# The first two tiles of a hybrid encoder layer: a second DMA queue, high parts on VectorE, filling products on TensorE, and low-weight products inside the sweep

## The chip, the cores and the metric

The kernel runs on one core of a Trainium2 chip. The metric is the device time of one execution in microseconds (us), as the median of several runs. The engines are TensorE (PE; its weight loads are PEld), VectorE (DVE), ScalarE (ACT), GpSimd (POOL) and SyncE (SP), which here only starts DMAs.

## The reference

One inference step of a hybrid streaming layer, for a prompt of 1024 frames and a running stream of 32 frames, which the kernel treats together as T = 1056 columns. Only the first product matters here: z = rmsnorm(x) @ w_in.

```python
D_MODEL = 1024; SEQ = 1024; DEC_SEQ = 32
SSM_WIDTH = D_MODEL // 2; POOL_WIDTH = D_MODEL // 2
IN_WIDTH = SSM_WIDTH + POOL_WIDTH + 2 * D_MODEL

n = rmsnorm(h, g_mix[l])
z = n @ w_in[l]
u_ssm = z[..., :SSM_WIDTH]                      # tiles 0 to 3 of the kernel
u_pool = z[..., SSM_WIDTH:SSM_WIDTH + POOL_WIDTH]
gate_ssm, gate_pool = ...                       # the other 16 tiles of z
a_out = ssm_branch(u_ssm, ...); p_out = pool_branch(u_pool, ...)
h = h + (sigmoid(gate_ssm) * a_out + sigmoid(gate_pool) * p_out) @ w_out[l]
n2 = rmsnorm(h, g_ffn[l])
h = h + (silu(n2 @ w_ffn_gate[l]) * (n2 @ w_ffn_up[l])) @ w_ffn_down[l]
y = rmsnorm(h, g_final)
```

## The kernel before

Everything is float32, and each product is made of three products of rounded parts: a value v is split into a high part (v rounded to the matmul's input type fp32r, by a copy) and a low part (v minus its high part). A product of weights w and data x is then w_hi·x_hi + w_hi·x_lo + w_lo·x_hi, added up in PSUM. x stands turned in memory (`x_turned`, channels in the partitions), in 8 channel blocks k of 128 x 1056. A "slab" holds the 8 blocks of 128 x 128 weights of one output tile, and there are two slab buffers (`stage`, `w_hi`, `w_lo`, slot 0 and 1). One output tile of 128 x 1056 takes three PSUM banks of 352 columns (BLK), so one pass (one k, one kind of product, one tile) is 3 matmuls, and a whole tile is 8 x 3 x 3 = 72 matmuls. Bank group a holds even tiles, group b odd ones.

The order of the work is written out by hand, engine by engine; nothing is scheduled by a planner. Each engine runs its own list, and semaphores join them.

Tiles 0 and 1 (the head) are made together while x still arrives. SP starts the DMAs in this order: gains, x block 0, the first half (k = 0 to 3) of slab 0 and of slab 1, x blocks 1 and 2, the two second halves (`second_in`), x blocks 3 to 7, then the rest. ACT scales and rounds each x block (`take_hi(k)`, x_hi) and rounds the slab halves (`half(s, h)`, w_hi). DVE makes x_lo from xs, gains and x_hi. POOL makes w_lo for whole slabs (`lo`) once ACT has both halves (`hi_ready`). PE (L588 to L604) sweeps over k: w_hi·x_hi for both tiles (6 matmuls), then w_hi·x_lo for both tiles (6). Behind the sweep come the low-weight products w_lo·x_hi: 8 passes for tile 0 (24 matmuls), `tile_done` 1, then 8 for tile 1 (24), `tile_done` 2.

Tile 2 uses slot 0 again. Its slab's rounding on ACT (`split(2, ...)`) waits for `tile_done` 1, since it overwrites w_hi; POOL's w_lo of it waits for ACT; and PE starts tile 2 when that w_lo is there (`lo_ready` 3) and bank group a has been copied out (`raw_u(0)`, `evac_done` 1). The same for tile 3 behind `tile_done` 2. The ACT list goes on from there: split(2), raw_u(0), two squares of x for the norm, split(3), raw_u(1), a sine, more squares. DVE's list waits for that sine, and the row of inverse roots, which PE needs behind tile 3, ends this list.

## Time and profile before

| what | value |
|---|---|
| time of the kernel before, median of 3 runs | 1288.75 us (1285.69 to 1288.85) |
| the profiled execution: time, span | 1285.04 us, 1283.2 us |
| PE busy in the span | 1244.1 us (97%) |
| first matmul of the head starts | 7.15 us |
| tile 2 starts on PE | 33.82 us |

Times in the profile are counted from the span's start. A row of the timeline gives the start, the time from the start of the first to the end of the last instruction of the row, the engine, the source line, the operation, what it writes and reads, its shape and the count; in square brackets stands how long the engine was idle before it and what ended that. Matmuls overlap, so their pace is read from the starts of successive rows, not from one duration. [...]

### The profile page before, as it was taken

The page shows a single profiled execution, that of the slowest core. Times are in us where ns is not written, and L with a number is a line of the kernel's source. Part 1 is how long each engine was busy: PE and PEld are TensorE (multiplying, and loading weights), DVE is VectorE, ACT ScalarE, POOL GpSimd, SP SyncE. Part 2 cuts the span into 40 slices and gives each one's busy share as a digit, 9 for nine tenths or more (in the row PEclk, how much of TensorE's full clock was granted, in tenths as well). Part 3 has the DMA queues.
Part 4 walks back from the last instruction along what each step waited for, and adds up shares of the span by engine and source line. Part 5 has one row for each costly group of instructions (what it writes and reads, how often), then busy time and mean ns, then how long its engine had stood idle before and what let it go on. Part 6 is the DMA issues. An engine that isn't in the chain of part 4 may idle for free.

```text
span 1283.2 us, 20999 instructions
## 1 busy us (share of the span) xinstructions
PE 1244.1 (97%) x8670; PEld 1234.3 (96%) x8670; DVE 691.7 (54%) x827; ACT 408.8 (32%) x585; POOL 555.7 (43%) x336
## 2 busy tenths in 40 slices
PE   7999999999999999997999999999999999999997
PEld 7999899999999999996999999999999999999997
DVE  6795598828455633267844343434343444343455
ACT  5622311415122223212542323242324242424431
POOL 2212121211212244416884746474747474747731
PEclk9999999999999999998999999999999999999998
DMA  9369512154254431112112121212121212021103
GB/s 321 100 140 170 130 60 86 34 124 156 78 175 150 169 115 33 50 34 66 33 41 59 44 57 35 66 34 66 34 66 34 66 34 66 34 66 34 66 13 123
DMA packets 126290, 104.73 MB, mean 82 GB/s; under 512 B 9569, under 2 KB 112097, under 8 KB 126209
## 3 DMA queue, kind: packets, MB, share of 16 engines
q1 hardware_dynamic: 125056, 103.46, 27.9%
q8 instruction: 67, 1.10, 0.3%
q10 hardware_dynamic: 1152, 0.06, 0.1%
q14 instruction: 15, 0.11, 0.0%
HBM read 82.80 MB, written 17.43 MB: 78 GB/s over the span
## 4 chain that ended last, share of the span: by engine, by line
PE 48%; DVE 3%; POOL 2%; issue 1%; ACT 0%; POOLq 0%; DVEq 0%; ACTq 0%
PE psum L753 29%; PE psum L789 14%; PE psum L825 3%; POOL w_lo L1319 1%; PE psum L740 1%; DVE f_lo L1383 1%; DVE low_a L1383 1%; PE psum L841 0%; DVE hT L1383 0%; POOL sum L1326 0%; DVE gs L1383 0%; DVE f_u L1383 0%; PE psum L852 0%; DVE hT L1914 0%; DVE raw_a L1383 0%
## 5 line engine op out<-in xcount | busy, mean ns | idle before, releaser
L1278 POOL TENSOR_TENSOR w_lo<-stage,w_hi 128x1024 fp32r<-128x1024 f32 (+1 forms) x50 | 122.7, 2454 | 425.1 <-ACT w_hi L887 413.9
L753 PE MATMUL psum<-op_hi,w_hi 128*128 128x264 f32 x1120 | 228.4, 285 | 4.6 <-POOL w_lo L1319 2.8
L753 PE MATMUL psum<-op_hi,w_lo 128*128 128x264 f32 x1120 | 226.4, 283 | 0.0
L1383 DVE TENSOR_TENSOR hT<-psum,hT 128x1056 f32<-128x1056 f32 (+2 forms) x104 | 113.0, 1087 | 152.3 <-PE psum L789 80.8
L753 PEld LDWEIGHTS psum<-op_hi,w_hi 128*128 128x128 f32 x1120 | 173.4, 189 | 5.3 <-POOL w_lo L1319 3.2
L753 PEld LDWEIGHTS psum<-op_hi,w_lo 128*128 128x128 f32 x1120 | 174.0, 189 | 0.0
L566 PE MATMUL psum<-x_hi,w_hi 128*128 128x352 f32 x720 | 155.1, 324 | 3.2 <-DVE UP L1383 2.7
L566 PE MATMUL psum<-x_hi,w_lo 128*128 128x352 f32 x720 | 154.3, 323 | 0.0
L566 PE MATMUL psum<-x_lo,w_hi 128*128 128x352 f32 x720 | 154.3, 323 | 0.0
L753 PE MATMUL psum<-low_a,w_hi 128*128 128x264 f32 x720 | 146.3, 285 | 0.0
L566 PEld LDWEIGHTS psum<-x_hi,w_hi 128*128 128x128 f32 x720 | 121.5, 188 | 4.6 <-issue 3.6
L566 PEld LDWEIGHTS psum<-x_lo,w_hi 128*128 128x128 f32 x720 | 122.0, 188 | 0.0
L566 PEld LDWEIGHTS psum<-x_hi,w_lo 128*128 128x128 f32 x720 | 121.9, 188 | 0.0
L887 ACT ACTIVATE w_hi<-stage 128x1024 fp32r<-128x1024 f32 (+1 forms) x48 | 48.3, 1005 | 226.4 <-PE psum L566 209.3
L753 PEld LDWEIGHTS psum<-low_a,w_hi 128*128 128x128 f32 x720 | 111.8, 188 | 0.0
L1319 POOL TENSOR_TENSOR w_lo<-pair_y,w_hi 128x512 fp32r<-128x512 f32 x50 | 71.2, 1427 | 64.3 <-ACT w_hi L1117 63.0
L1319 POOL TENSOR_TENSOR w_lo<-stage,w_hi 128x512 fp32r<-128x512 f32 x50 | 67.6, 1356 | 57.0 <-ACT w_hi L1117 55.7
L789 PE MATMUL psum<-f_hi,w_hi 128*128 128x352 f32 x384 | 82.7, 324 | 0.0
L789 PE MATMUL psum<-f_hi,w_lo 128*128 128x352 f32 x384 | 82.3, 323 | 0.0
L789 PE MATMUL psum<-f_lo,w_hi 128*128 128x352 f32 x384 | 82.2, 323 | 0.0
L753 PE MATMUL psum<-low_b,w_hi 128*128 128x264 f32 x400 | 81.3, 285 | 0.0
L1383 DVE TENSOR_TENSOR part<-psum,part 128x528 f32<-128x528 f32 x20 | 14.0, 701 | 99.1 <-PE psum L753 99.1
(262 smaller groups left out, 2259.8 us busy)
## 6 DMA issues: line engine op xcount, KB each, us to landing
stage<-in_w_in SPq DMA_DIRECT2D x22, 512.0 KB, 4.9
stage<-in_w_ffn_up SPq DMA_DIRECT2D x14, 512.0 KB, 3.8
stage<-in_w_ffn_down SPq DMA_DIRECT2D x12, 512.0 KB, 3.8
pair_y<-in_w_ffn_gate SPq DMA_DIRECT2D x12, 512.0 KB, 4.7
stage<-in_w_ffn_gate SPq DMA_DIRECT2D x10, 512.0 KB, 3.9
pair_y<-in_w_ffn_down SPq DMA_DIRECT2D x10, 512.0 KB, 4.2
xs<-in_x_turned SPq DMA_DIRECT2D x8, 528.0 KB, 8.0
mp_scratch<-gate_t SPq DMA_DIRECT2D x8, 528.0 KB, 3.4
```

Source lines behind the costliest of these rows:

```text
L566: mm = pe.matmul(banks[:, b, 0:BLK], w[:, slot, col:col + P], x[:, k, b * BLK:(b + 1) * BLK], start=(i == 0 and step == 0), stop=(i == len ...
L740: mm = pe.matmul((bank_b if n % 2 else bank_a)[:, b, 0:BLK], w[:, n // 4, col:col + P], x[:, r, b * BLK:(b + 1) * BLK], start=(r == 0 and ...
L753: mm = pe.matmul(out[:, b, :], w[:, slot, k * P:(k + 1) * P], x[:, b * HB:(b + 1) * HB], start=(first and k == 0 and step == 0), stop=(k = ...
L789: mm = pe.matmul((bank_b if n % 2 else bank_a)[:, b, 0:BLK], w[:, slot, (n % 4) * P:(n % 4 + 1) * P], x[:, r, b * BLK:(b + 1) * BLK], star ...
L825: mm = pe.matmul(out, w[:, n // 4, col:col + P], x[:, r, c0:c0 + c], start=(f == 0 and r == 0 and step == 0), stop=(f == 1 and r == 1 and ...
L887: act.activation(to[:, slot, 0:cols], stage[:, slot, 0:cols], ACT.Copy).then_inc(hi_ready, 1)
L1278: pool.tensor_tensor(to[:, slot, 0:cols], stage[:, slot, 0:cols], hi[:, slot, 0:cols], ALU.subtract).then_inc(lo_ready, 1)
L1319: pool.tensor_tensor(w_lo4[:, slot % 4, :], product_raw(st, i), w_hi4[:, slot % 4, :], ALU.subtract).then_inc(piece_lo, 1)
L1383: return dve.tensor_tensor(out, a, b, op)
```

## The change

Four edits, all in the head. (1) x block 0 arrives in two pieces, columns 0 to 351 and 352 to 1055, each with its own semaphore, and ACT makes its x_hi in the same two pieces. (2) The first halves of slabs 0 and 1 are issued from ACT's DMA queue at the start of ACT's list instead of from SP's queue, and their high parts are made by DVE (ahead of its x_lo list) instead of by ACT; ACT's second halves also wait for DVE's first halves. (3) PE first does 8 products of `ones` with itself (128 x 128, float32), whose result nobody reads; in k = 0 its order goes by column block b (both tiles each) instead of by tile. (4) Inside the sweep, behind the passes of k = 4 to 7, PE does the low-weight passes of k - 4 for both tiles; behind the sweep only those of k = 4 to 7 are left, 4 passes for tile 0 and 4 for tile 1.

```diff
--- before.py
+++ after.py
@@ -281,7 +281,7 @@
 
 
         consts_in, inv_in, prm_in, gains_in = sem("consts_in"), sem("inv_in"), sem("prm_in"), sem("gains_in")
-        bc_in, first_half = sem("bc_in"), sem("first_half")
+        bc_in, first_half, xs_first = sem("bc_in"), sem("first_half"), sem("xs_first")
         second_in = [sem("second_in0"), sem("second_in1")]
         xs_in = [sem(f"xs_in{k}") for k in range(KD)]
         x_in = [sem(f"x_in{i}") for i in range(TT)]
@@ -378,9 +378,8 @@
                 sp.dma_start(x_t[0:tok(tt), tt % XT_SLOTS, :], src).then_inc(x_in[tt], 16)
 
             sp.dma_start(gains[:], t_in["p_gains"]).then_inc(gains_in, 16)
-            load_xs(0)
-            slab(0, 0, [(slab3(0)[:, 0:4], w_in[:, 0:4, 0:P])])
-            slab(1, 1, [(slab3(1)[:, 0:4], w_in[:, 0:4, P:2 * P])])
+            for c0, c1 in ((0, BLK), (BLK, T)):
+                sp.dma_start(xs[:, 0, c0:c1], xT[0:P, c0:c1]).then_inc(xs_in[0] if c0 else xs_first, 16)
             load_xs(1)
             load_xs(2)
             for s in range(2):
@@ -585,20 +584,33 @@
                                    start=first, stop=last)
                 return mm
 
+            pe.wait_ge(ones_ready, 1)
+            for _ in range(8):
+                pe.matmul(aux[:, 0, 0:P], ones[:, :], ones[:, :], start=True, stop=True)
+            for b in range(3):
+                if b < 2:
+                    pe.wait_ge(x_hi_ready, b + 1)
+                for n in range(2):
+                    if b == 0:
+                        pe.wait_ge(first_half, n + 1)
+                    pe.matmul((bank_b if n else bank_a)[:, b, 0:BLK], w_hi[:, n, 0:P], x_hi[:, 0, b * BLK:(b + 1) * BLK],
+                              start=True, stop=False)
             for k in range(KD):
-                pe.wait_ge(x_hi_ready, k + 1)
-                for n in range(2):
-                    if k == 0:
-                        pe.wait_ge(first_half, n + 1)
-                    if k == KD // 2:
-                        pe.wait_ge(hi_ready, n + 1)
-                    pair_pass(k, n, w_hi, x_hi, k == 0, False)
+                if k:
+                    pe.wait_ge(x_hi_ready, k + 2)
+                    for n in range(2):
+                        if k == KD // 2:
+                            pe.wait_ge(hi_ready, n + 1)
+                        pair_pass(k, n, w_hi, x_hi, False, False)
                 pe.wait_ge(x_lo_ready, k + 1)
                 for n in range(2):
                     pair_pass(k, n, w_hi, x_lo, False, False)
+                if k >= KD // 2:
+                    for n in range(2):
+                        pe.wait_ge(lo_ready, n + 1)
+                        pair_pass(k - KD // 2, n, w_lo, x_hi, False, False)
             for n in range(2):
-                pe.wait_ge(lo_ready, n + 1)
-                for k in range(KD):
+                for k in range(KD // 2, KD):
                     mm = pair_pass(k, n, w_lo, x_hi, False, k == KD - 1)
                 mm.then_inc(tile_done, 1)
             pe.wait_ge(lo_ready, 3)
@@ -891,11 +903,11 @@
                 return 16 * (s // 2 + 1) + (64 if s >= S_OUT else 16 * ((s - S_GLU) // 2 + 1) if s >= S_GLU else 0)
 
 
-            def half(s, h):
-
-                act.wait_ge((second_in if h else stage_in)[s], 16)
-                cols = slice(h * SLAB // 2, (h + 1) * SLAB // 2)
-                act.activation(w_hi[:, s, cols], stage[:, s, cols], ACT.Copy).then_inc(hi_ready if h else first_half, 1)
+            def second_half(s):
+
+                act.wait_ge(second_in[s], 16)
+                act.wait_ge(first_half, s + 1)
+                act.activation(w_hi[:, s, SLAB // 2:], stage[:, s, SLAB // 2:], ACT.Copy).then_inc(hi_ready, 1)
 
             def take_hi(k):
                 act.wait_ge(xs_in[k], 16)
@@ -917,16 +929,18 @@
                     ins = act.activation(o, i0, ACT.Copy)
                 ins.then_inc(evac_done, 1)
 
+            for s in range(2):
+                act.dma_start(slab3(s)[:, 0:4], w_in[:, 0:4, s * P:(s + 1) * P]).then_inc(stage_in[s], 16)
             act.wait_ge(ones_ready, 1)
             act.activation(head[:, :], zeros[:, :], ACT.Copy)
             act.wait_ge(gains_in, 16)
-            take_hi(0)
-            half(0, 0)
-            half(1, 0)
+            for i, (c0, c1) in enumerate(((0, BLK), (BLK, T))):
+                act.wait_ge(xs_in[0] if c0 else xs_first, 16)
+                act.activation(x_hi[:, 0, c0:c1], xs[:, 0, c0:c1], ACT.Copy, scale=gains[:, 0, 0:1]).then_inc(x_hi_ready, 1)
             take_hi(1)
             take_hi(2)
-            half(0, 1)
-            half(1, 1)
+            second_half(0)
+            second_half(1)
             for k in range(3, KD):
                 take_hi(k)
             square(0)
@@ -1388,9 +1402,12 @@
             dve.memset(ones[:, :], 1.0).then_inc(ones_ready, 1)
 
             dve.wait_ge(gains_in, 16)
+            for s in range(2):
+                dve.wait_ge(stage_in[s], 16)
+                dve.tensor_copy(w_hi[:, s, 0:SLAB // 2], stage[:, s, 0:SLAB // 2]).then_inc(first_half, 1)
             for k in range(KD):
                 dve.wait_ge(xs_in[k], 16)
-                dve.wait_ge(x_hi_ready, k + 1)
+                dve.wait_ge(x_hi_ready, k + 2)
                 dve.scalar_tensor_tensor(x_lo[:, k, :], xs[:, k, :], gains[:, 0, k:k + 1], x_hi[:, k, :], MUL,
                                          SUB).then_inc(x_lo_ready, 1)
```

PE's list at the sweep's end, before (from the first matmul of x block 7 to the first of tile 2; `w_hi`, `w_lo` are the parts of the weights, `x_hi`, `x_lo` of x):

```order
L584 MATMUL psum<-x_hi,w_hi 128x352 [waits x_hi_ready]
L584 MATMUL psum<-x_hi,w_hi 128x352 x5
L584 MATMUL psum<-x_lo,w_hi 128x352 [waits x_lo_ready]
L584 MATMUL psum<-x_lo,w_hi 128x352 x5
L584 MATMUL psum<-x_hi,w_lo 128x352 [waits lo_ready]
L584 MATMUL psum<-x_hi,w_lo 128x352 x23
L584 MATMUL psum<-x_hi,w_lo 128x352 [waits lo_ready]
L584 MATMUL psum<-x_hi,w_lo 128x352 x23
L566 MATMUL psum<-x_hi,w_hi 128x352 [waits evac_done,lo_ready]
```

and after, the same stretch:

```order
L583 MATMUL psum<-x_hi,w_hi 128x352 [waits x_hi_ready]
L583 MATMUL psum<-x_hi,w_hi 128x352 x5
L583 MATMUL psum<-x_lo,w_hi 128x352 [waits x_lo_ready]
L583 MATMUL psum<-x_lo,w_hi 128x352 x5
L583 MATMUL psum<-x_hi,w_lo 128x352 [waits lo_ready]
L583 MATMUL psum<-x_hi,w_lo 128x352 x2
L583 MATMUL psum<-x_hi,w_lo 128x352 [waits lo_ready]
L583 MATMUL psum<-x_hi,w_lo 128x352 x26
L565 MATMUL psum<-x_hi,w_hi 128x352 [waits evac_done,lo_ready]
```

What moved: 6 low-weight matmuls (3 for each tile) stand behind each of the last four blocks, and of the 48 behind the sweep 24 are left (the last 24 of the x26), 12 of them ahead of `tile_done` 1, where it was 24.

ACT's list at the start, before (`head` is the first activation, ahead of the x blocks):

```order
L921 ACT_TABLE_LOAD
L921 ACTIVATE head<-zeros 128x16 [waits ones_ready]
L902 ACTIVATE x_hi<-xs,gains 128x1056 [waits xs_in0,gains_in]
L898 ACTIVATE w_hi<-stage 128x512 [waits stage_in0]
L898 ACTIVATE w_hi<-stage 128x512 [waits stage_in1]
L902 ACTIVATE x_hi<-xs,gains 128x1056 [waits xs_in1]
L902 ACTIVATE x_hi<-xs,gains 128x1056 [waits xs_in2]
L898 ACTIVATE w_hi<-stage 128x512 [waits second_in0]
L898 ACTIVATE w_hi<-stage 128x512 [waits second_in1]
```

and after:

```order
L933 DMA stage<-in_w_in 128x4x128 x2
L935 ACT_TABLE_LOAD
L935 ACTIVATE head<-zeros 128x16 [waits ones_ready]
L939 ACTIVATE x_hi<-xs,gains 128x352 [waits xs_first,gains_in]
L939 ACTIVATE x_hi<-xs,gains 128x704 [waits xs_in0]
L914 ACTIVATE x_hi<-xs,gains 128x1056 [waits xs_in1]
L914 ACTIVATE x_hi<-xs,gains 128x1056 [waits xs_in2]
L910 ACTIVATE w_hi<-stage 128x512 [waits first_half,second_in0]
L910 ACTIVATE w_hi<-stage 128x512 [waits first_half,second_in1]
```

What moved: two DMA issues came to the front, the two roundings of first halves are gone, and x block 0 takes two instructions.

DVE's list at the start, before:

```order
L1388 MEMSET ones 128x128
L1394 SCALAR_TENSOR_TENSOR x_lo<-xs,gains,x_hi 128x1056 [waits x_hi_ready,xs_in0,gains_in]
L1394 SCALAR_TENSOR_TENSOR x_lo<-xs,gains,x_hi 128x1056 [waits x_hi_ready,xs_in1]
L1394 SCALAR_TENSOR_TENSOR x_lo<-xs,gains,x_hi 128x1056 [waits x_hi_ready,xs_in2]
L1394 SCALAR_TENSOR_TENSOR x_lo<-xs,gains,x_hi 128x1056 [waits x_hi_ready,xs_in3]
```

and after:

```order
L1402 MEMSET ones 128x128
L1407 CAST w_hi<-stage 128x512 [waits stage_in0,gains_in]
L1407 CAST w_hi<-stage 128x512 [waits stage_in1]
L1411 SCALAR_TENSOR_TENSOR x_lo<-xs,gains,x_hi 128x1056 [waits x_hi_ready,xs_in0]
L1411 SCALAR_TENSOR_TENSOR x_lo<-xs,gains,x_hi 128x1056 [waits x_hi_ready,xs_in1]
L1411 SCALAR_TENSOR_TENSOR x_lo<-xs,gains,x_hi 128x1056 [waits x_hi_ready,xs_in2]
```

What moved: two roundings (CAST) of slab halves, each with a wait for its transfer, stand ahead of all x_lo.

## Rows read from the trace of the kernel before

**Rows 1.** The page's busy line: busy us (share of the span) xinstructions.
```profile
PE 1244.1 (97%) x8670; PEld 1234.3 (96%) x8670; DVE 691.7 (54%) x827; ACT 408.8 (32%) x585; POOL 555.7 (43%) x336
```
**Rows 2.** Timeline of PE: start us, us, engine line op out<-in xcount [idle before <-releaser].
```profile
7.15 2.10 PE L584 MATMUL psum<-x_hi,w_hi 128*128 128x352 f32 x6 [7.15 <-ACT w_hi L898]
...
12.57 1.48 PE L584 MATMUL psum<-x_lo,w_hi 128*128 128x352 f32 x6
13.89 1.13 PE L584 MATMUL psum<-x_hi,w_hi 128*128 128x352 f32 x6
...
17.73 1.12 PE L584 MATMUL psum<-x_hi,w_hi 128*128 128x352 f32 x6
19.28 1.24 PE L584 MATMUL psum<-x_lo,w_hi 128*128 128x352 f32 x6 [0.42 <-DVE x_lo L1394]
...
26.12 7.84 PE L584 MATMUL psum<-x_hi,w_lo 128*128 128x352 f32 x48
33.82 0.75 PE L566 MATMUL psum<-x_hi,w_hi 128*128 128x352 f32 x3
...
57.01 2.28 PE L578 MATMUL psum<-diag,ones 128*128 128x128 f32 x18
```
**Rows 3.** Timeline of ACT in the head and behind tile 0.
```profile
5.32 1.17 ACT L902 ACTIVATE x_hi<-xs,gains 128x1056 fp32r<-128x1056 f32 x1 [3.05 <-DMA xs<-in_x_turned]
6.40 1.13 ACT L898 ACTIVATE w_hi<-stage 128x512 fp32r<-128x512 f32 x2
8.59 2.47 ACT L902 ACTIVATE x_hi<-xs,gains 128x1056 fp32r<-128x1056 f32 x2 [1.06 <-DMA xs<-in_x_turned]
10.97 1.14 ACT L898 ACTIVATE w_hi<-stage 128x512 fp32r<-128x512 f32 x2
...
30.22 1.06 ACT L887 ACTIVATE w_hi<-stage 128x1024 fp32r<-128x1024 f32 x1 [8.22 <-PE psum L584]
...
39.60 0.23 ACT L941 ACTIVATE pt<-pt 128x32 f32<-128x32 f32 x1
```
**Rows 4.** Timeline of DVE in the head, asked for short windows.
```profile
9.87 2.61 DVE L1394 SCALAR_TENSOR_TENSOR x_lo<-xs,gains,x_hi 128x1056 fp32r<-128x1056 f32 x2 [1.92 <-ACT x_hi L902]
13.98 1.87 DVE L1394 SCALAR_TENSOR_TENSOR x_lo<-xs,gains,x_hi 128x1056 fp32r<-128x1056 f32 x1 [1.50 <-ACT x_hi L902]
15.77 3.45 DVE L1394 SCALAR_TENSOR_TENSOR x_lo<-xs,gains,x_hi 128x1056 fp32r<-128x1056 f32 x1
```
**Rows 5.** Timeline of POOL: slabs 0, 1 and 2.
```profile
11.66 3.07 POOL L1278 TENSOR_TENSOR w_lo<-stage,w_hi 128x1024 fp32r<-128x1024 f32 x1 [11.20 <-ACT w_hi L898]
14.69 3.42 POOL L1278 TENSOR_TENSOR w_lo<-stage,w_hi 128x1024 fp32r<-128x1024 f32 x1
31.36 2.41 POOL L1278 TENSOR_TENSOR w_lo<-stage,w_hi 128x1024 fp32r<-128x1024 f32 x1 [13.25 <-ACT w_hi L887]
```
**Rows 6.** DMA issues at 1.20, 1.66, 2.16 us: out<-in queue xcount, KB, us to landing.
```profile
xs<-in_x_turned SPq DMA_DIRECT2D x1, 528.0 KB, 4.0
stage<-in_w_in SPq DMA_DIRECT2D x1, 256.0 KB, 4.3
...
stage<-in_w_in SPq DMA_DIRECT2D x1, 256.0 KB, 4.7
```
**Rows 7.** Windows: us, busy (x) of PE, PEld, DVE, ACT, POOL, PEclk, DMA share, GB/s.
```profile
2.00:3.00 1.00, 0.00 (x0) 0.00 (x0) 0.00 (x0) 0.25 (x2) 0.00 (x0) 1.00 0.75 99
...
4.00:5.00 1.00, 0.00 (x0) 0.00 (x0) 0.00 (x0) 0.00 (x0) 0.00 (x0) 1.00 1.04 335
```
**Rows 8.** Groups by line and shape: busy us, mean ns | idle before.
```profile
L1862 DVE COPY gs<-psum 128x528 f32<-128x528 f32 x10 | 7.1, 708 | 14.2 <-PE psum L753 14.2
...
L902 ACT ACTIVATE x_hi<-xs,gains 128x1056 fp32r<-128x1056 f32 x8 | 9.4, 1178 | 5.5 <-DMA xs<-in_x_turned 5.1
```
**Rows 9.** Timeline of PE around its two longest idle times inside the span.
```profile
588.37 0.75 PE L740 MATMUL psum<-f_hi,w_hi 128*128 128x352 f32 x3 [3.17 <-DVE f_u L1383]
...
596.18 1.25 PE L740 MATMUL psum<-f_hi,w_hi 128*128 128x352 f32 x3 [6.09 <-DVE f_lo L1383]
```

## The prediction

> **What bounds the kernel now.** I read the busy shares first: TensorE is busy in 97% of the span [rows 1], so what counts is when it starts and where it waits. Then the timeline of PE in the head [rows 2]: nothing until 7.15, then 6-matmul passes at 0.30 us per matmul ((12.57 - 7.15)/18), from about 13.4 us on at 0.16 us ((17.73 - 13.89)/24). That is the half and the full clock; the window view shows a granted 1.00 throughout, so in the head I go by the pace. The one wait inside the head stands at 19.28: the low pass of x block 4 (the fifth) waits 0.42 us for DVE's x_lo. DVE's rows say why it is late [rows 4]: an x_lo alone takes 1.3 us (2.61 for two), the one of block 3 takes 1.87 and that of block 4 takes 3.45, from 15.77 to 19.22. POOL's two w_lo instructions run at that time and take 3.07 and 3.42, where slab 2's takes 2.41 with DVE at small work [rows 5]. The second ends at 18.11, and x_lo of block 4 ends 1.1 us later: it stood still until POOL was done. Laid end to end the holdings fit: POOL's first began to work when x_lo of block 2 ended (12.48) and ended 14.73, x_lo of block 3 ended 15.85, POOL's second 18.11 and x_lo of block 4 at 19.22, each about its own undisturbed length behind the one before.
>
> At the other end of the head, 24 low-weight matmuls of tile 0 run from 26.12 to about 29.96 (26.12 + 24 x 0.16). ACT then rounds slab 2 (30.22, [rows 3]), POOL makes its low part (31.36 to 33.77, [rows 5]), and tile 2 starts at 33.82 [rows 2]. So 3.86 us pass from tile 0's last matmul to tile 2's first, and tile 1's 24 low-weight matmuls (3.84 us) cover them, with nothing to spare.
>
> **The change part by part.** The sum needs two dates: when the low pass of block 4 can start, and how many matmuls stand between it and `tile_done` 1.
>
> Pieces of block 0, second queue, rounding on DVE. Before, block 0 lands at 1.20 + 4.0 = 5.2 us, the slab halves at 1.66 + 4.3 = 6.0 and 2.16 + 4.7 = 6.9 [rows 6]. From 4 us on the DMA engines are full (share 1.04, [rows 7]); a second queue brings no bandwidth, and only the ramp between 2 and 3 us (share 0.75, 99 GB/s) can be filled better by slabs issued about 1 us sooner. Bounds: 0 and the missing quarter of that microsecond; I take 0.2 us earlier for everything later. The first three transfers (1040 KB) are then all there at 6.7 to 6.9, in whatever order. DVE's rounding of 512 columns is not in the trace; the nearest rows are its copy of 528 columns from PSUM, 0.71 us [rows 8], and ACT's own of 512, 1.13 us for two, overlapping [rows 3]. I take 0.6, bounds 0.3 and 0.8. ACT's piece of 704 columns lies between 1.18 for 1056 [rows 8] and 0.6 for 512, about 0.8. So x_hi of block 0 is whole at about 7.7 where it was at 6.5, DVE is free at 7.5, x_lo of block 0 comes at 9.0, and the low pass of block 0 starts about 9.05: the same as before, in which PE then finished six cold matmuls. What starts earlier (one or two matmuls on piece 1) buys nothing, since the rest of k = 0 waits. Bounds: 0.5 us sooner, 1 us later, both hidden, as the next step shows.
>
> Fillers. Eight float32 products are 16 records; behind tile 3 such records come at 0.127 us at full clock (2.28/18, [rows 2]), at half clock 0.25, so they last 2 to 4 us from about 1.1. They collide with nothing, as PE has no data before 5 us. What they buy is an earlier rise of the clock. Before, it rose 6.2 us after the first matmul. Later in the trace an idle time of 3.17 us leaves the full clock (the next 3 matmuls take 0.75 us), one of 6.09 us does not (3 matmuls take 1.25 us, [rows 9]). The hole after the fillers, some 3 us with few matmuls in it, is of the first kind. At full clock the 48 matmuls from the low pass of block 0 to that of block 4 take 7.7 us and PE is there at 16.8; at half clock until 13.4 it is there at about 18.8, as before. Either way it waits until 19.2: **the fillers' gain of up to 2.0 us goes into a longer wait for x_lo of block 4.**
>
> x_lo of block 4. Blocks 1 to 7 go the old way. Their arrival is set by bytes, POOL starts when ACT has rounded the second half of slab 0 (10.97 before, right behind block 2), and both POOL instructions stand between. The lock-like sequence above is unchanged, so x_lo of block 4 comes at 19.2 less the 0.2. Bounds: 0.7 later, if POOL gets in ahead of block 2's x_lo; 2.6 earlier (16.6) if the two engines did not exclude each other.
>
> [...]
>
> Low-weight passes inside the sweep. Before, from 19.28 to `tile_done` 1 there are 6 + 36 + 24 = 66 matmuls: 10.7 us, 29.96. After, the same 42, plus 24 moved in (6 behind each of the blocks 4 to 7), plus 12 left of tile 0: 78. `tile_done` 1 comes 12 x 0.16 = 1.9 us later, and the earlier work on tile 1 is no use, since tile 2 needs slot 0. POOL's low parts are ready (14.7 and 18.1) when the first of the new passes comes at 20.2, so they wait for nothing. Behind `tile_done` 1 only 12 matmuls of tile 1 are left to cover 3.86 us: PE waits 1.9 us there, for POOL, where it waited none. Tile 2 starts at 33.82 + 1.92 - 0.2 = 35.5.
>
> Does it come back later? ACT's list behind `tile_done` 1 (slab 2, the copy out, squares, the sine at 39.60, [rows 3]) hangs on it instruction by instruction, DVE's list hangs on the sine, and PE's next dependence, the roots' rows at 57.01 [rows 2], on DVE's list. All shift together, and behind them PE is the bound. A shift costs its full size.
>
> **The sum.** +1.92 (cover and place of `tile_done` 1) - 0.2 (transfers) + 0 (fillers, pieces, rounding: hidden) = +1.7 us. The profiled execution took 1285.04 (span 1283.2), so 1286.7; the runs' median stands at 1288.75, 3.7 higher, and on it the sum gives 1290.4. I predict 1290.4 us.
>
> **Rivals.** (A) Slab half 1 lands late, because x blocks on SP's queue go between its pieces. Rounding it stands ahead of all x_lo on DVE. If it lands with block 2, at 9.8 (ACT takes blocks 1 and 2 without a gap from 8.59, [rows 3]), x_lo of block 0 starts at 10.4; five x_lo of 1.3 and POOL's two of 2.4, one at a time from there, of which x_lo of block 0 and a part of block 1 pass before POOL comes, end at 10.4 + 6.5 + 4.8 = 21.7 at the latest and, with overlaps at their starts as in the rows, 20.5: 1.3 to 2.5 above the forecast. Landing behind the second halves (11.5) it would be 5.6 over before. I take +3.5: 1292.2. For it: a slab piece is 512 bytes, an x piece 4 KB, and the queues share engines that are full; against it: the slabs are issued first. It decides from a landing after about 8 us.
> [...] No row of before has two loaded queues.
> (B) Faster: the exclusion between DVE and POOL does not hold here, and x_lo of block 4 is there at 16.6. PE, warm, takes the low pass at 16.8, the first new pass at 17.8, that of tile 1 behind POOL at 18.2, and 69 matmuls later, 29.3, comes `tile_done` 1: -0.7 - 0.2 = -0.9 us, 1287.9. It decides from a low pass of block 4 before 19.28 - 1.92 = 17.4. Against it stand the 3.45 us of rows 4.
> (C) The fillers don't raise the clock and the later start of k = 0 pushes its rise back. Half clock until 14.5 is free (48 matmuls fit until 19.2); beyond that each microsecond costs 0.47; until 16.5, +0.9: 1291.3.
>
> **Chances.** Forecast 0.60, A 0.20, B 0.10, C 0.10. The forecast's own range, with the scatter of the runs (1285.69 to 1288.85), is 1287.4 to 1291.5. The range that holds 8 in 10 goes down to 1286.4 (B, or a median on the low runs) and up to 1293.3 (most of A). A measurement tells from no change what exceeds 0.3%, 3.9 us. Faster by that needs a cause beyond every case here: 0.04. Slower needs A's upper half: 0.11. Within: 0.85.
>
> **What would show it.** Right: a low pass of block 4 starting between 18.9 and 19.3 behind a wait of over 1 us for DVE; x_lo of block 4 lasting over 3 us and ending about 1.1 us behind POOL's second w_lo; a new PE wait of about 1.9 us for POOL ahead of tile 2, which starts near 35.5; all later marks shifted by the same. Wrong: block 4's low pass before 17.4 (B), a DVE rounding of slab 1 after 8.5 (A), a pace of 0.30 us beyond 14.5 (C), or tile 2 starting before 33.8.

## The result: slower by 0.36%, and the profile after

The changed kernel's median is 1291.5 us (1290.12 to 1293.66, 20 runs), that of the kernel before, run beside it, 1287.56 us (1282.96 to 1291.23, 20 runs). The ratio of runs timed side by side is 1.0036 [1.0028, 1.0044], about +4.6 us; the medians lie 3.9 us apart. The time lies within the predicted range, but the forecast sum was +1.7 us. The profiled executions took 1291.23 us (span 1289.4) and 1285.04 us (span 1283.2); the second is 2.5 us below its kernel's median, so rows of the two traces differ by more than the medians do.

First the page's busy line of the changed kernel, against [rows 1]:
```profile
PE 1250.7 (97%) x8686; PEld 1239.6 (96%) x8686; DVE 688.2 (53%) x829; ACT 408.0 (32%) x584; POOL 556.0 (43%) x336
```
Sixteen records are new on PE, the eight float32 fillers, yet PE is busy 6.6 us longer. The fillers are 3.7 us of that; something else lasts longer too. The timeline of PE of the changed kernel answers to [rows 2]:
```profile
1.15 3.72 PE L589 MATMUL psum<-ones 128*128 128x128 f32 x16 [1.15 <-DVE ones L1402]
...
7.37 0.96 PE L596 MATMUL psum<-x_hi,w_hi 128*128 128x352 f32 x4 [0.80 <-ACT x_hi L939]
8.81 2.13 PE L583 MATMUL psum<-x_lo,w_hi 128*128 128x352 f32 x6 [0.47 <-DVE x_lo L1411]
10.73 1.49 PE L583 MATMUL psum<-x_hi,w_hi 128*128 128x352 f32 x6
12.06 1.12 PE L583 MATMUL psum<-x_lo,w_hi 128*128 128x352 f32 x6
...
16.91 1.12 PE L583 MATMUL psum<-x_hi,w_hi 128*128 128x352 f32 x6
19.22 1.24 PE L583 MATMUL psum<-x_lo,w_hi 128*128 128x352 f32 x6 [1.19 <-DVE x_lo L1411]
20.30 1.12 PE L583 MATMUL psum<-x_hi,w_lo 128*128 128x352 f32 x6
...
28.93 4.96 PE L583 MATMUL psum<-x_hi,w_lo 128*128 128x352 f32 x30
35.64 0.75 PE L565 MATMUL psum<-x_hi,w_hi 128*128 128x352 f32 x3 [1.74 <-POOL w_lo L1292]
...
590.12 0.76 PE L752 MATMUL psum<-f_hi,w_hi 128*128 128x352 f32 x3 [3.17 <-DVE f_u L1397]
```
Read it from the pace. The pass at 8.81 takes 0.32 us per matmul, the one at 12.06 takes 0.16: from about 11.5 us on the clock is full, about 2 us earlier than before. It had been full once already. The four matmuls at 7.37 take 0.96 us together, where four at half clock take 1.54 (the row of e_wait_filled, below), and the windows of the changed kernel show the stretch between (columns as in [rows 7]; the granted clock, PEclk, is the third number from the end, as a share of the full one):
```profile
7.00:8.00 1.00, 0.63 (x4) 0.62 (x4) 0.57 (x1) 0.32 (x1) 0.00 (x0) 1.00 0.96 355
...
9.00:10.00 1.00, 1.00 (x4) 1.00 (x5) 0.25 (x1) 0.84 (x2) 0.00 (x0) 0.50 1.11 344
```
So behind the fillers the clock was up at 7.4 us, fell at about 8 for some 3.4 us, and came back. PE is through with its work at 18.0 and waits 1.19 us instead of 0.42 for x_lo of block 4, which comes when it came before (19.22 against 19.28). Behind the sweep comes the loss: tile 0's last low-weight matmul ends at 28.93 + 18 x 0.16 = 31.8, and tile 2 starts at 35.64 instead of 33.82, behind a wait of 1.74 us for POOL that was not there. The row at 590.12 stood at 588.37 [rows 9], so the head's 1.8 us are still there (1.75) half a millisecond later, not grown.

The timeline of DVE of the changed kernel, its two new roundings and the x_lo of block 4, against [rows 4]:
```profile
3.84 0.43 DVE L1407 CAST w_hi<-stage 128x512 fp32r<-128x512 f32 x1 [2.74 <-DMA stage<-in_w_in]
5.66 0.43 DVE L1407 CAST w_hi<-stage 128x512 fp32r<-128x512 f32 x1 [1.39 <-DMA stage<-in_w_in]
...
15.71 3.46 DVE L1411 SCALAR_TENSOR_TENSOR x_lo<-xs,gains,x_hi 128x1056 fp32r<-128x1056 f32 x1
```
And POOL's, against [rows 5]:
```profile
14.63 3.42 POOL L1292 TENSOR_TENSOR w_lo<-stage,w_hi 128x1024 fp32r<-128x1024 f32 x1
...
33.21 2.38 POOL L1292 TENSOR_TENSOR w_lo<-stage,w_hi 128x1024 fp32r<-128x1024 f32 x1 [15.16 <-ACT w_hi L899]
```
The x_lo ends at 19.17, 1.12 us behind POOL's 18.05, as before the change. POOL's slab 2 ends at 35.59, and tile 2 starts right behind.

The DMA issues at 0.75 (ACT's queue) and 1.19 (SP's) us of the changed kernel, with the microseconds to landing, against [rows 6]:
```profile
stage<-in_w_in ACTq DMA_DIRECT2D x1, 256.0 KB, 3.0
...
xs<-in_x_turned SPq DMA_DIRECT2D x1, 176.0 KB, 3.1
...
xs<-in_x_turned SPq DMA_DIRECT2D x1, 352.0 KB, 4.8
...
stage<-in_w_in ACTq DMA_DIRECT2D x1, 256.0 KB, 4.4
```
The last two were issued at 1.6 and 1.2. So the half of slab 0 lands at 3.8 us, the first piece of x block 0 at 4.3, the half of slab 1 at 5.6, and x block 0 is whole at 6.4. No queue starved.

Behind the head, two kinds of rows differ. Below are the turns of the loop over tiles (three of them, each marked by an idle time of PE) and the loop's neighbours, in the timeline of PE of the changed kernel:
```profile
617.67 0.75 PE L752 MATMUL psum<-f_hi,w_hi 128*128 128x352 f32 x3 [0.28 <-DVE hT L1397]
...
791.58 0.51 PE L765 MATMUL psum<-op_hi,w_hi 128*128 128x264 f32 x2 [1.97 <-issue]
...
921.71 0.51 PE L765 MATMUL psum<-op_hi,w_hi 128*128 128x264 f32 x2 [1.93 <-issue]
...
924.92 0.64 PE L765 MATMUL psum<-op_hi,w_hi 128*128 128x264 f32 x2
...
1053.10 0.51 PE L765 MATMUL psum<-op_hi,w_hi 128*128 128x264 f32 x2 [1.65 <-POOL w_lo L1333]
...
1225.45 0.44 PE L837 MATMUL psum<-f_hi,w_hi 128*128 128x384 f32 x1 [1.00 <-DVE gs L1397]
```
The same places in the kernel before:
```profile
616.03 0.75 PE L740 MATMUL psum<-f_hi,w_hi 128*128 128x352 f32 x3 [0.25 <-DVE hT L1383]
...
789.33 0.51 PE L753 MATMUL psum<-op_hi,w_hi 128*128 128x264 f32 x2 [1.37 <-POOL w_lo L1319]
...
919.37 0.50 PE L753 MATMUL psum<-op_hi,w_hi 128*128 128x264 f32 x2 [1.86 <-issue]
...
1048.95 0.51 PE L753 MATMUL psum<-op_hi,w_hi 128*128 128x264 f32 x2 [1.41 <-POOL w_lo L1319]
...
1221.28 0.44 PE L825 MATMUL psum<-f_hi,w_hi 128*128 128x384 f32 x1 [1.00 <-DVE gs L1383]
```
From the first to the last of these rows it is 605.25 us before and 607.78 after: +2.5. The three turns' waits sum to 4.64 before and 5.55 after: +0.9. The rest is a half-speed stretch, which the windows of the changed kernel show (columns: us, PE busy, granted clock, DMA share, GB/s):
```profile
919.00:923.00 4.00, 2.07 (x17) 0.98 0.02 4
923.00:926.40 3.40, 3.40 (x17) 0.52 0.00 0
```
After the idle time of 1.93 us that ends at 921.71, the granted clock is 0.52 for 3.4 us, the lower level; half of that is lost, some 1.6 us. Another such stretch stands at 1264 us in the tail (behind the loop the changed kernel takes 63.95 us to the span's end, the kernel before 61.9). Both traces of the unchanged kernel lack these two. They are fast executions (1285.04 and 1284.79 us, mean granted clock 0.993, where the mean over its runs beside the experiments is 0.990), and ten of all fourteen traces have the stretch in the tail, so the profiled difference of 6.2 us overstates the median's.

Last, what no engine's row shows: the page's part on DMA queues counts instruction fetches, 16 KB each (1.10 MB in 67). The kernel before:
```profile
q8 instruction: 67, 1.10, 0.3%
```
The changed kernel:
```profile
q8 instruction: 70, 1.15, 0.4%
```
At the turn near 790 us the kernel before fetches at 786.7 and 790.1, the changed one at 787.0, 789.0 and 792.6. The three more are one at each turn.

### The profile page after: what moved, and what is told of

It reads as the page before. It is cut to its first block, busy times and chain, and to the rows that moved or that the text cites. A ratio compares the mean times of both kernels' runs of the same rounds, so it can differ in the third digit from the quotient of the medians.

```text
span 1289.4 us, 21036 instructions
## 1 busy us (share of the span) xinstructions
PE 1250.7 (97%) x8686; PEld 1239.6 (96%) x8686; DVE 688.2 (53%) x829; ACT 408.0 (32%) x584; POOL 556.0 (43%) x336
## 3 DMA queue, kind: packets, MB, share of 16 engines
q8 instruction: 70, 1.15, 0.4%
## 4 chain that ended last, share of the span: by engine, by line
PE 48%; DVE 3%; POOL 2%; issue 1%; ACT 0%; POOLq 0%; DVEq 0%; ACTq 0%
PE psum L765 29%; PE psum L801 14%; PE psum L837 4%; POOL w_lo L1333 1%; PE psum L752 1%; DVE f_lo L1397 1%; DVE low_a L1397 1%; PE psum L853 0%; DVE hT L1397 0%; POOL sum L1340 0%; DVE gs L1397 0%; DVE f_u L1397 0%; PE psum L864 0%; DVE hT L1931 0%; DVE raw_a L1397 0%
```

## The experiments

Each was timed beside the kernel before, 11 or 12 runs of each (i_again: 5), the kernels a to h on one chip, i_best, j and k on another, i_again on a third. The measured ratios, with what the one trace of each shows:

| kernel | starts from | ratio [95%] | fetches | tile 2 at (us) |
|---|---|---|---|---|
| the change | | 1.0036 [1.0028, 1.0044] | 70 | 35.64 |
| a_low_back | after | 1.0007 [0.9996, 1.0018] | 70 | 33.72 |
| b_low_in | before | 1.0018 [1.0007, 1.0028] | 67 | 36.36 |
| c_no_fill | after | 1.0004 [0.9993, 1.0015] | 67 | 35.44 |
| d_fill | before | 1.0018 [1.0009, 1.0027] | 70 | 34.01 |
| e_wait_filled | after | 1.0009 [0.9998, 1.0021] | 70 | 33.70 |
| f_tiny | before | 1.0022 [1.0010, 1.0035] | 70 | 34.60 |
| g_fill_loop | before | 0.9996 [0.9982, 1.0011] | 67 | 33.91 |
| h_same | before | 1.0005 [0.9993, 1.0017] | 67 | 33.73 |
| i_best | before | 0.9996 [0.9984, 1.0007] | 67 | 31.91 |
| i_again | before | 0.9965 [0.9951, 0.9978] | 67 | 33.85 |
| j_change_loop | after | 1.0019 [1.0009, 1.0030] | 67 | 35.16 |
| k_tiny4 | before | 1.0000 [0.9987, 1.0012] | 67 | 34.84 |

The last column is of one execution. In f_tiny and k_tiny4, whose order behind the fillers is that of the kernel before, tile 2 comes 0.8 and 1.0 us late because x block 1 landed late (ACT takes it at 9.38 and 9.61 us, at 8.59 before).

**a_low_back**: the changed kernel with all low-weight passes behind the sweep again.
```diff
-                if k >= KD // 2:
-                    for n in range(2):
-                        pe.wait_ge(lo_ready, n + 1)
-                        pair_pass(k - KD // 2, n, w_lo, x_hi, False, False)
             for n in range(2):
-                for k in range(KD // 2, KD):
+                pe.wait_ge(lo_ready, n + 1)
+                for k in range(KD):
```


> The changed kernel with its low-weight products all behind the sweep again; pieces, second queue, VectorE rounding and fillers stay. Theory S (the later tile_done 1 costs 1.8 us and each microsecond of it is paid once at the end): tile 2 starts at 33.7 to 33.9 with no wait for POOL, the low pass of block 4 still starts at 19.2 behind a wait of about 1.2 us, and the time falls by 1.8 us against the changed kernel, which leaves 2 to 3 us over the kernel before. Rival D (the fillers, by shifting when the clock's half-speed stretches fall, bring the other 2 to 3 us): the same as S here. Rival O (all of the loss comes with the low-weight order, 1.8 us in the head and the rest by what the shift does to the later loop turns and the clock): the time falls by about 4.2 us, to the kernel before within 0.5 us.

Measured: 1.0007. In the timeline of PE the new wait is gone and tile 2 is where it was:
```profile
19.20 1.23 PE L583 MATMUL psum<-x_lo,w_hi 128*128 128x352 f32 x6 [0.65 <-DVE x_lo L1408]
...
33.72 0.75 PE L565 MATMUL psum<-x_hi,w_hi 128*128 128x352 f32 x3
```
The order of the low-weight passes alone makes the late tile 2. The time falls by 0.29% (3.7 us), more than the 1.9 us of the head; by the medians it falls by 1.9 us and stays 2.0 above the kernel before. So how much is left is not settled by this run.

**b_low_in**: the other way round, the kernel before with those passes within the sweep.
```diff
+                if k >= KD // 2:
+                    for n in range(2):
+                        pe.wait_ge(lo_ready, n + 1)
+                        pair_pass(k - KD // 2, n, w_lo, x_hi, False, False)
             for n in range(2):
-                pe.wait_ge(lo_ready, n + 1)
-                for k in range(KD):
+                for k in range(KD // 2, KD):
```


> The kernel before with the low-weight products inside the sweep alone; no fillers, no pieces, no second queue. Theory S: tile 2 starts at 35.7, +1.9 us over the kernel before in the head and in the whole. Rival D: the same +1.9, since there are no fillers. Rival O: +4 to +4.6 us in the whole, the same as the full change.

Measured: 1.0018, +2.3 us. The timeline of PE:
```profile
19.94 1.23 PE L584 MATMUL psum<-x_lo,w_hi 128*128 128x352 f32 x6 [1.18 <-DVE x_lo L1397]
...
36.36 0.75 PE L566 MATMUL psum<-x_hi,w_hi 128*128 128x352 f32 x3 [1.74 <-POOL w_lo L1281]
```
The wait of 1.74 us is there without any other part of the change, and +2.3 us [+0.9, +3.6] is less than the 4.0 to 4.6 of rival O. This execution's head starts at 6.94 us, earlier than before, but x block 1 lands late (ACT takes it at 9.24 us, at 8.59 before), and the marks behind are 0.7 us late. Its clock is full at about 11.3 us and block 4's low pass waits 1.18 us though no filler runs: both move from execution to execution by themselves.

**c_no_fill**: the changed kernel without its fillers.
```diff
-            pe.wait_ge(ones_ready, 1)
-            for _ in range(8):
-                pe.matmul(aux[:, 0, 0:P], ones[:, :], ones[:, :], start=True, stop=True)
```


> The changed kernel without the 8 filling products. In the head all theories expect the pace to stay at 0.30 us until after 12 us, PE to reach the low pass of block 4 at 18.8 to 19.6 instead of 18.0, and tile 2 at 35.6 to 36.0. Theory S: the whole within 0.4 us of the changed kernel. Rival D: 2 to 3 us faster than the changed kernel. Rival O: within 0.4 us of it.

Measured: 1.0004. The timeline of PE:
```profile
35.44 0.75 PE L565 MATMUL psum<-x_hi,w_hi 128*128 128x352 f32 x3 [1.74 <-POOL w_lo L1289]
```
The head keeps its loss, the time loses 4 us by the ratios (1.7 by the medians: 1289.85 us, 2.3 above the kernel before), and the fetches are 67 again. That fillers cost something where no row of the head shows it, as rival D has it, is against the prediction.

**d_fill**: the kernel before with nothing but the eight fillers.
```diff
+            pe.wait_ge(ones_ready, 1)
+            for _ in range(8):
+                pe.matmul(aux[:, 0, 0:P], ones[:, :], ones[:, :], start=True, stop=True)
```


> The kernel before with the 8 filling products alone. The clock rises sooner than 13.3 us, PE waits longer for x_lo of block 4, and tile 2 starts at 33.8 as before. Theory S: the whole the same as the kernel before within 0.4 us. Rival D: 2 to 3 us slower. Rival O: the same as the kernel before.

Measured: 1.0018, +2.3 us, with tile 2 at 34.01 (33.82 before) and 70 fetches. The clock was up by about 10.5 us, and the wait for x_lo took it all back:
```profile
19.47 1.25 PE L584 MATMUL psum<-x_lo,w_hi 128*128 128x352 f32 x6 [1.18 <-DVE x_lo L1397]
```
Theory S is out by it (0 within 0.4 us). Neither part (h_same) 0.05%, passes alone (b) 0.18%, fillers alone (d) 0.18%, the whole change 0.36%: in these the two losses add. The two kernels that take one loss out of the changed one (a 0.07%, c 0.04%) lie lower than that by their ratios, and where it would have them by their medians (+2.0 and +2.3 us).

**e_wait_filled**: the changed kernel with three of tile 0's low-weight passes in the wait for x_lo of block 4, the others behind the sweep.
```diff
+                if k == KD // 2:
+                    pe.wait_ge(lo_ready, 1)
+                    for j in range(3):
+                        pair_pass(j, 0, w_lo, x_hi, False, False)
                 pe.wait_ge(x_lo_ready, k + 1)
...
-                for k in range(KD // 2, KD):
+                pe.wait_ge(lo_ready, n + 1)
+                for k in range(0 if n else 3, KD):
```


> The changed kernel with another place for the low-weight products: three passes of tile 0 (9 matmuls) stand ahead of the low pass of block 4, where PE waits for VectorE; all others stand behind the sweep, tile 0 first, so that tile 1's 24 cover the preparation of tile 2 again. Head, all theories: no wait for x_lo of block 4 or one under 0.3 us, tile_done 1 and tile 2 earlier by the wait that is filled, so tile 2 at 32.4 to 33.3 instead of 33.8 (before) and 35.6 (changed). Theory C: the fillers' shift of the code stays, 70 fetches, so about -1 + 2 = +1 us over the kernel before in the whole. Rival K: the same, since the fillers work as well; with neither cost, -1 us.

Measured: 1.0009, tile 2 at 33.70, later than the 32.4 to 33.3 expected. In this execution piece 2 of x block 0 came late, the head began behind it, and the clock was full only at about 14.0 us:
```profile
8.02 1.54 PE L596 MATMUL psum<-x_hi,w_hi 128*128 128x352 f32 x4 [1.73 <-ACT x_hi L940]
```
The question went on to i_best.

**f_tiny**: is it what the fillers do (columns, clock) or that they are there? As many instructions, one column each.
```diff
+            pe.wait_ge(ones_ready, 1)
+            for _ in range(8):
+                pe.matmul(aux[:, 0, 0:1], ones[:, :], ones[:, 0:1], start=True, stop=True)
```


> The kernel before with 8 products of one column ahead of the head: the same 32 more instructions in PE's code as the 8 fillers, but almost no work. Head as before: pace 0.30 us to about 13 us, tile 2 at 33.8. Theory C (the fillers cost by the 32 instructions, which shift the code of the loop behind them, so that each of its three turns fetches one more block of 16 KB and PE waits longer there): 70 fetches instead of 67, three in each turn, turns of 1.7 to 2.0 us, and about +2 us in the whole, as with the full fillers. Rival K (they cost by their work, through the clock): 0 within 0.5 us, whatever the fetches.

Measured: 1.0022, +2.8 us, and in the page:
```profile
q8 instruction: 70, 1.15, 0.4%
```
**g_fill_loop**: the full fillers, but as a loop, so that the program holds one instead of eight.
```diff
+            pe.wait_ge(ones_ready, 1)
+            with pe.Fori(0, 8) as _i:
+                pe.matmul(aux[:, 0, 0:P], ones[:, :], ones[:, :], start=True, stop=True)
```


> The kernel before with the 8 full fillers written as a loop of 8 rounds over one product: the same work, a quarter or less of the added code. Head as with the fillers: the clock rises before 12 us, PE waits over 0.9 us for x_lo of block 4, tile 2 at 33.8 to 34.0. Theory C: 67 fetches, two per turn, and the whole as before within 0.5 us. Rival K: about +2 us.

Measured: 0.9996, no loss, and in the page:
```profile
q8 instruction: 67, 1.10, 0.3%
```
The same products, a clock as early (full at about 11.1 us, 10.5 in d_fill), another length of program: the length is what costs.

**h_same**: the kernel before with no edit at all, as a measure of the comparison itself.

> The kernel before once more, unchanged, as a measure of what eleven runs can tell, and for a second trace of it. All theories: a ratio of 1.000 within 0.0010; 67 fetches; the waits at the three turns of the loop between 1.4 and 1.9 us; half-speed stretches at other places than in the first trace.

Measured: 1.0005 [0.9993, 1.0017]; a comparison of equals can stand 0.05% off. The waits at the turns are 1.38, 1.73 and 1.40 us. Its half-speed stretches stand at the same places as in the first trace (545, 593 and 1276 us), not at others as expected.

**k_tiny4**: half as many tiny products.
```diff
+            pe.wait_ge(ones_ready, 1)
+            for _ in range(4):
+                pe.matmul(aux[:, 0, 0:1], ones[:, :], ones[:, 0:1], start=True, stop=True)
```


> The kernel before with 4 products of one column ahead of the head, 16 more instructions in PE's code instead of 32. Head as before. Theory C ties the loss to the third fetch in the loop's turns, not to the number of instructions: with 70 fetches +2 us as with 8 of them, with 67 fetches 0. A rival, by which the loss grows with the instructions added, gives +1.2 us at either count.

Measured: 1.0000, 67 fetches. Between 4 and 8 products (16 and 32 instructions) the loop's code, by the fetches (67 and 70), crosses into one block more, and the cost comes with it (0.0 and +2.8 us). The interval reaches +1.5 us, so a cost that grows with the instructions (half of f_tiny's 2.8 would be 1.4) is unlikely by it but not shut out.

**j_change_loop**: the whole change, its fillers written as the loop.
```diff
-            for _ in range(8):
+            with pe.Fori(0, 8) as _i:
```


> The changed kernel in full, with its 8 fillers written as a loop. Head as in the changed kernel: tile 2 at 35.4 to 35.8 behind a wait of 1.7 us for POOL. Theory C: 67 fetches, and the whole falls from 1.0036 of the kernel before to 1.0014, the 1.8 us of the head alone. Rival K: 1.0036 stays.

Measured: 1.0019, 67 fetches: half of the change's loss is gone, and what is left, +2.4 us, is near the head's 1.9. The timeline of PE:
```profile
35.16 0.75 PE L565 MATMUL psum<-x_hi,w_hi 128*128 128x352 f32 x3 [1.74 <-POOL w_lo L1292]
```
**i_best**: the kernel before, with looped fillers and with four of tile 0's low-weight passes in the two waits for x_lo, one ahead of block 3's low pass and three ahead of block 4's.
```diff
+            pe.wait_ge(ones_ready, 1)
+            with pe.Fori(0, 8) as _i:
+                pe.matmul(aux[:, 0, 0:P], ones[:, :], ones[:, :], start=True, stop=True)
...
+                if k in (3, 4):
+                    pe.wait_ge(lo_ready, 1)
+                    for j in ((0,) if k == 3 else (1, 2, 3)):
+                        pair_pass(j, 0, w_lo, x_hi, False, False)
                 pe.wait_ge(x_lo_ready, k + 1)
...
-                for k in range(KD):
+                for k in range(0 if n else 4, KD):
```


> The kernel before with two things alone: the fillers as a loop, and four low-weight passes of tile 0 in the two waits for VectorE (one ahead of the low pass of block 3, three ahead of that of block 4); everything else low-weight behind the sweep, tile 0 first. Head: the waits of 0.37 and 1.18 us of the kernel with looped fillers are filled, so tile 2 starts at 32.2 to 32.7 instead of 33.8. Theory C (code position costs, work of the fillers does not): 67 fetches and 1.3 to 1.6 us faster than before in the whole, so 1286.1 on a median of 1287.6, a ratio of 0.9987. Rival K: the fillers' 2 us come on top, +0.7 us.

Measured: 0.9996 [0.9984, 1.0007]. The timeline of PE:
```profile
15.12 0.64 PE L584 MATMUL psum<-x_hi,w_lo 128*128 128x352 f32 x3
...
17.92 1.61 PE L584 MATMUL psum<-x_hi,w_lo 128*128 128x352 f32 x9
19.36 1.14 PE L584 MATMUL psum<-x_lo,w_hi 128*128 128x352 f32 x6
...
26.12 5.92 PE L584 MATMUL psum<-x_hi,w_lo 128*128 128x352 f32 x36
31.91 0.75 PE L566 MATMUL psum<-x_hi,w_hi 128*128 128x352 f32 x3
```
The nine matmuls at 17.92 fill the wait, block 4's low pass starts without one, and `tile_done` 1 comes 12 matmuls sooner while tile 1's 24 still cover POOL: tile 2 starts 1.9 us earlier than before. In this execution the head does what it should; the median gained less than that (1286.08 against 1286.93 us). The clock was full from the first matmul of the head on (7.31 us), which helps it.

**i_again**: the same code once more, in another session.

> The kernel with looped fillers and filled waits once more, since its first eleven runs could not tell 1.4 us from nothing. All theories: tile 2 at 31.9 to 32.5; theory C: 67 fetches and a ratio of 0.9985 to 0.9995. If the head's gain of 1.9 us were lost again further on, the ratio would be 1.000 or more.

Measured: 0.9965 [0.9951, 0.9978], 1283.52 us against 1287.3 (5 and 9 runs). The profiled execution, the slowest of the five (1286.79 us), misses what all theories expected of the head. The timeline of PE:
```profile
10.76 2.13 PE L584 MATMUL psum<-x_hi,w_hi 128*128 128x352 f32 x6 [0.74 <-ACT x_hi L909]
...
19.92 1.60 PE L584 MATMUL psum<-x_hi,w_lo 128*128 128x352 f32 x9
...
33.85 0.75 PE L566 MATMUL psum<-x_hi,w_hi 128*128 128x352 f32 x3
```
PE waits for x block 1, goes at half clock from about 8 until about 14.9 us, and comes too late for the wait that the nine matmuls should fill, so tile 2 starts where it did before the change. The gain of 1.9 us that i_best's trace shows is thus not had in each execution. Two sessions of one code, on two chips, lie 0.31% apart, with intervals that don't meet, so an interval here understates what differs from session to session, and this scatter is larger than any single loss of 0.18% above: those rest on being found more than once. A mean of the two, weighted by their runs, is about 0.9987, by their intervals 0.9983. The version beats the changed kernel in both; over the kernel before, a gain of about 2 us is likely but not shown beyond this scatter.

## Why the prediction was right in the head and short by more than half in the sum

**The number.** The forecast of 1290.4 us stands 1.1 below the measured 1291.5, and that close by luck: the median of 3 runs under it (1288.75) was 1.2 above that of 20 (1287.56), and from there the sum of +1.7 gives 1289.3. The upper end of the range came from rival A, which did not happen.

**Lost cover and place of `tile_done` 1, +1.92: right.** Tile 2 came 1.82 us later in the changed kernel, with 1.74 us of wait for POOL. a_low_back removes the wait, b_low_in makes it, j_change_loop (1.0019) and b_low_in (1.0018) price it at about +2.3 us, the forecast size within their intervals. c_no_fill, with the same late head, came out at 1.0004 and touches it only with its interval's end (1.0015). That the rest of the lists shifts along is right too: the sine stands at 41.38 us instead of 39.60.

**x_lo of block 4: right.** 3.46 us, ending 1.12 us behind POOL. Rival B (no exclusion) is out. That the two engines exclude each other is my reading of the two traces: 3.46 us here (3.45 before) for an operation that takes 1.32 alone (x_lo of block 0, at 7.43 us), beside a w_lo on POOL that takes 3.42 where slab 2's takes 2.38.

**Pieces, queue, rounding: hidden, as forecast.** DVE's roundings took 0.43 us each (0.6 taken, within 0.3 to 0.8), ACT's piece of 704 columns 0.88 (0.8 taken), the low pass of block 0 started at 8.81 (9.05). The transfers' -0.2 came out as -0.06 at block 4's low pass. Rival A did not come: slab half 1 was there at 5.6 us and not at 9.8. Its ground, that slab pieces of 512 bytes fall behind x pieces of 4 KB in engines that are full, was an assumption of mine that no run shows: in this trace the four landings (3.8, 4.3, 5.6 and 6.4 us) follow the order of issue (0.75, 1.19, 1.2 and 1.6), with a DMA share of 1.08 from 3 to 5 us.

**Fillers raise the clock: in part; the gain goes into the wait: right.** The eight fillers are 16 records (two for a product, as the 18 behind tile 3 are for nine products, [rows 2]) and took 3.72 us from 1.15, or 0.23 us a record; I had taken 2 to 4 us from 1.1. The first matmul of the head came behind them with an idle time of 0.18 us in this trace, without one in e_wait_filled and j_change_loop (5.07 and 4.99 us). The wait grew from 0.42 to 1.19 us, and the pass behind it did not move. Rival C is out for this trace. But the clock did not stay up over the hole behind the fillers, as I had taken it to: it was full at 7.4 us, 0.50 from 9 to 11 and full again from about 11.5. Of the eight traces with full fillers five have the full clock for some of the head's first matmuls (the change, g, i_best, i_again, j), of the six without (f_tiny and k_tiny4 among them) none does. When it is full for good is another matter: with full fillers from before 7.3 us (i_best) to 14.9 (i_again), 10.5 in d_fill, 13.3 in a_low_back and 14.0 in e_wait_filled, without them at 11.3 (b_low_in) to 13.4. Nor did my comparison with [rows 9] hold beyond its trace: behind the same idle time of 3.16 to 3.18 us the three matmuls take 0.75 us in nine traces and 1.25 in five (b, d, i_again, j, k).

**The step that failed: "+ 0 (fillers, pieces, rounding: hidden)", with "all later marks shifted by the same".** I priced the fillers by where they run. They also lengthen PE's program: eight unrolled products move the code of everything behind them, and by the count of fetches the loop of three turns then spans one more 16 KB block, fetched at each turn (3 fetches at a turn for 2, 70 in all for 67). f_tiny, with as many instructions and next to no work, costs +2.8 us, d_fill +2.3; g_fill_loop, with all the work and few instructions, and k_tiny4, with half of them, cost nothing. Looping the fillers in the changed kernel takes back 0.17%, some 2.2 us (measured in two sessions). No one of these is beyond the 0.31% between sessions, but all point the same way. So of the +4.6 us the head has about half and the length of the program the other.

By which path the fetch turns into time is less sure. The waits at the turns average 1.81 us in the five traces with 70 fetches (15 turns) and 1.63 in the nine with 67 (27 turns): 0.5 us over three turns. The stretches at half clock are the larger candidate: all five with 70 take 607.4 to 608.1 us for the loop and have one such stretch in it, of the nine with 67 six take 605.2 to 605.6 and have none, and three (c, g and i_best) have one and take 607.0 to 607.9. One stretch costs 1.6 us, so 5 in 5 against 3 in 9 would be 1.1 us on average. Together they make 1.6 us of the 2.2, from one trace each. The record of all runs, most of them without a trace, points the same way: the granted clock of a whole execution has a mean of 0.9884 over the 66 runs of the kernels with 70 fetches and of 0.9899 over 196 runs with 67, the kernel before among them. Among runs of one kernel 0.001 of clock goes with 0.69 us, so the difference is worth 1.0 us.

That the longer idle time at the turn brings the stretch is supported by where they stand. All eight stretches in the loop begin within 2 us behind a turn whose wait was 1.84 us or more. There are 16 such turns, 8 of the 15 with 70 fetches and 8 of the 27 with 67. None of the 26 shorter waits has a stretch behind it. But the other eight long waits have none either (1.97 us in the changed kernel, 1.88 in k_tiny4), and i_again, with the code of i_best, lacks the stretch that i_best has, so what decides between them stays open.

Nor did additivity hold everywhere: c_no_fill (+0.5 us, with a head 1.6 us late) and a_low_back (+0.9, with 70 fetches) both came out 1 to 1.5 us lower by their ratios than their parts add up to, which is within what i_best and i_again show between sessions.

## What to carry to other kernels

Before products are moved ahead of a release, count what remains between the release and the next thing that needs it: 12 matmuls moved here cost 1.9 us because tile 1's low-weight products had been the cover for ACT and POOL on slab 2. Fill a wait with just as much work as it is long, taken from the tile that is released first (nine matmuls at 17.92 in i_best), and leave the cover alone; where a late transfer closes the wait, as in i_again's trace, the filled work gains nothing. Filling instructions have a second price, their place in the program: write them as a loop, and compare the count of instruction fetches before and after, since a loop with much code in it can pay at every turn for code that was added long before it, as the three turns here do (3 fetches for 2 at each, some 2.2 us in all). And compare more than one session before an effect of 0.2% is believed.

## What the runs showed of the hardware that I had not expected

- Instructions are fetched in blocks of 16 KB (67 or 70 fetches, 1.10 or 1.15 MB), and the count goes with a cost: eight tiny products ahead of the loop, 70 fetches, +2.8 us; four, 67 fetches, 0.0.
- A stretch of 3.4 us at a granted clock of 0.52 came behind an idle time of 1.93 us at a turn of the loop, but not behind one of 1.97 us at the turn before it; over all fourteen traces, behind 8 of 16 waits of 1.84 to 2.07 us and behind none of 26 shorter ones.
- A float32 product of one column is hardly shorter in the head than one of 128: f_tiny's 16 records took 3.58 us, the full ones 3.72.
- The same code differed by 0.31% between two sessions on two chips, each with an interval of 0.12% or 0.14% to either side.
